# Mixer stage of a four-layer network: norms with one root per token, branch operands split tile by tile, first gate units behind the retention

**Trace summary.** How to read it: one execution, slowest core, us unless ns; L and a number is a source line. 1 busy time by engine, 2 the same in 40 slices (tenths; PEclk the granted TensorE clock), 3 DMA queues, 4 the chain that set the end, 5 groups by cost and what they waited for, 6 DMA issues and landing times.

```text
span 3351.9 us, 42265 instructions
## 1 busy us (share of the span) xinstructions
PE 3210.0 (96%) x17384; PEld 2535.2 (76%) x17384; DVE 1826.0 (54%) x2794; ACT 1161.3 (35%) x1813; POOL 155.1 (5%) x129
## 2 busy tenths in 40 slices
PE   9999899999999889999899899999999989999999
PEld 6788778887677667888677587788877757778887
DVE  3854443343677744333477745664647775556463
ACT  4533233232443424232353322432334332333232
POOL 1221000000000010000000000100010000010000
PEclk9999889999999989999899999999999999999999
DMA  4210012222112112222221122223232202222322
GB/s 174 76 40 19 16 63 100 89 100 96 51 63 73 66 51 75 89 98 91 85 75 63 35 95 97 88 84 107 84 117 69 72 26 101 88 90 86 108 83 81
DMA packets 41563, 264.89 MB, mean 79 GB/s; under 512 B 4600, under 2 KB 4984, under 8 KB 13980
## 3 DMA queue, kind: packets, MB, share of 16 engines
q1 hardware_dynamic: 41364, 262.18, 22.9%
q10 hardware_dynamic: 8, 0.01, 0.0%
HBM read 260.07 MB, written 3.42 MB: 79 GB/s over the span
## 4 chain that ended last, share of the span: by engine, by line
PE 76%; DVE 8%; ACT 4%; issue 2%; DVEq 0%; ACTq 0%; POOL 0%; POOLq 0%
PE psum L339 22%; PE psum L340 22%; PE psum L341 22%; PE psum L757 1%; PE psum L925 1%; DVE w_lo L320 1%; ACT tiles L960 1%; PE psum L934 1%; DVE tiles L988 1%; PE psum L1889 1%; PE psum L1890 1%; PE psum L1891 1%; ACT xT L818 1%; PE psum L1801 1%; ACT w_hi L312 1%
## 5 line engine op out<-in xcount | busy, mean ns | idle before, releaser
L339 PE MATMUL psum<-hi,w_hi 128*128 128x512 f32 x3672 | 1478.4, 403 | 31.5 <-DVE lo L799 13.3
L340 PE MATMUL psum<-lo,w_hi 128*128 128x512 f32 x3672 | 1457.7, 397 | 0.0
L341 PE MATMUL psum<-hi,w_lo 128*128 128x512 f32 x3672 | 1456.7, 397 | 0.0
L339 PEld LDWEIGHTS psum<-hi,w_hi 128*128 128x128 f32 x3672 | 693.0, 189 | 214.5 <-issue 16.1
L320 DVE TENSOR_TENSOR w_lo<-ring,w_hi 128x1024 fp32r<-128x1024 f32 (+1 forms) x495 | 602.5, 1217 | 432.2 <-ACT w_hi L312 432.0
L312 ACT ACTIVATE w_hi<-ring 128x1024 fp32r<-128x1024 f32 (+1 forms) x495 | 505.3, 1021 | 932.1 <-PE psum L341 872.0
L340 PEld LDWEIGHTS psum<-lo,w_hi 128*128 128x128 f32 x3672 | 693.9, 189 | 169.5 <-issue 6.1
L341 PEld LDWEIGHTS psum<-hi,w_lo 128*128 128x128 f32 x3672 | 693.1, 189 | 170.0
L730 DVE SCALAR_TENSOR_TENSOR xT<-xT,psum 128x512 f32<-128x512 f32 x96 | 65.9, 686 | 229.2 <-PE psum L341 229.2
L960 ACT ACTIVATE tiles<-tiles,small 128x256 f32<-128x256 f32 (+3 forms) x176 | 95.0, 541 | 163.2 <-DVE small L988 162.8
L1569 DVE TENSOR_TENSOR tiles<-tiles 128x512 f32<-128x512 f32 x64 | 44.3, 692 | 180.6 <-ACT tiles L1561 180.6
(11 more groups left out here) (249 smaller groups left out, 2615.5 us busy)
## 6 DMA issues: line engine op xcount, KB each, us to landing
ring<-in_weights SPq DMA_DIRECT2D x211, 1024.0 KB, 4.8
ring<-in_weights SPq DMA_DIRECT2D x28, 704.0 KB, 4.0
ring<-in_weights SPq DMA_DIRECT2D x4, 896.0 KB, 4.5
ring<-in_weights SPq DMA_DIRECT2D x3, 832.0 KB, 4.3
xT<-in_x SPq DMA_DIRECT2D x8, 256.0 KB, 5.9
tiles<-bias_repeated SPq DMA_DIRECT2D x8, 256.0 KB, 7.1
out<-xT SPq DMA_DIRECT2D x8, 256.0 KB, 2.8
held<-in_const SPq DMA_DIRECT2D x1, 1344.0 KB, 7.6
```

The source lines that it names most:

```text
L339: pe.matmul(out, hi, rhs.hi(first + at), start=(at == 0), stop=False)
L340: pe.matmul(out, hi, rhs.lo(first + at), start=False, stop=False)
L341: last = pe.matmul(out, lo, rhs.hi(first + at), start=False, stop=(at == end))
```

**Timings so far.**

| what | value |
|---|---|
| time, median of three runs | 3353.85 us |
| profiled execution: time, span | 3353.76 us, 3351.9 us |
| TensorE busy (share of the span) | 3210.0 us (96%) |
| VectorE, ScalarE busy | 1826.0 us (54%), 1161.3 us (35%) |
| chain that ended last: PE, DVE, ACT | 76%, 8%, 4% |
| granted TensorE clock, mean over the span | 0.974 |
| granted clock 2730 to 2740, 2740 to 2745, 2745 to 2750, 2750 to 2780 us | 1.00, 0.62, 0.70, 1.00 |
| DVE reciprocal of a whole tile (L1755), mean | 3.35 us |
| ACT Square (L1735), Tanh (L1737) of a whole tile, mean | 0.62, 0.62 us |
| DVE operations of the short convolution (L1853, L1855), mean | 0.75 us |

**Computes.**

```python
o_da = diff_attention(q, k, v, lam, bias_dist)
o_da = (rmsnorm(o_da, da_subln_g[l]) * (1.0 - lam_init)).reshape(B, S, DA_V_W)     # 4 heads of 128
o_ret = rmsnorm(retention(rq, rk, rv), ret_norm_g[l]).reshape(B, S, RET_V_W)       # 4 heads of 64
o_ret = o_ret * jax.nn.silu(r_g)
o_sc = sc_b * causal_dwconv(sc_c * sc_x, sc_conv_w[l], sc_conv_b[l])
gates = jax.nn.sigmoid(gate_pre + b_gate[l]).reshape(B, S, N_BRANCH, D)
y = (gates[:, :, 0] * jnp.einsum('bse,ed->bsd', o_da, w_branch_da[l])
     + gates[:, :, 1] * jnp.einsum('bse,ed->bsd', o_ret, w_branch_ret[l])
     + gates[:, :, 2] * jnp.einsum('bse,ed->bsd', o_sc, w_branch_sc[l]))
x = x + jnp.einsum('bsd,de->bse', y, w_out[l])
```

**Modification.** A norm now sums its squares per token onto the partitions (`token_sums`), takes root and reciprocal of these few columns, and spreads them over the tile again with a product (`spread_tokens`); both helpers existed already. The six norms of a mixer are one piece of work with three ticks each, in fixed places among the retention's ticks; the last norm's sums and spread stand between the products of the first gate unit. The two Tanh of the retention's gate and the multiplication behind them stand ahead of the retention (`norms.open`). The split of the branch tiles is done tile by tile, in between the retention's ticks.

```diff
 def tile_norms(k, jobs, sq, th, factors, banks, ready):
-            pe.matmul(k.bank(banks[n % 2]), k.c(jobs[n][1]), sq[n % 2], start=True, stop=True).then_inc(mean_done, 1)
...
-            if jobs[n][4] is not None:
-                act.activation(th[n], jobs[n][4], ACT.Tanh, scale=0.5).then_inc(tanh_done, 1)
...
-            act.activation(sq[(n - 1) % 2], k.bank(banks[(n - 1) % 2]), ACT.Sqrt, bias=k.eps(1e-6)).then_inc(root, 1)
...
-            ch.then(dve.reciprocal(rs, rs))
...
+    def sums(pe, n):
+        pe.wait_ge(squared, n + 1)
+        if n >= 2:
+            pe.wait_ge(finished, n - 1)
+        token_sums(pe, k.bank(banks[n % 2]), sq[n % 2], k.c(jobs[n][1])[:, 0:P:P // jobs[n][2]]).then_inc(sums_done, 1)
+
+    def spread(pe, n):
+        pe.wait_ge(inverse, n + 1)
+        spread_tokens(k, pe, k.bank(banks[n % 2]), values[n % 2], jobs[n][2]).then_inc(spread_done, 1)
+
+    def tensor(pe, t):
+        n, step = t // 3, t % 3
+        if step == 0:
+            sums(pe, n)
+        elif step == 1:
+            spread(pe, n)
+
+    def scalar(act, t):
+        n, step = t // 3, t % 3
+        if step == 0:
+            ready(act, n)
...
+            act.activation(sq[n % 2], jobs[n][0], ACT.Square).then_inc(squared, 1)
+        elif step == 1:
+            act.wait_ge(sums_done, n + 1)
+            v = slice(0, TB * jobs[n][2])
+            act.activation(values[n % 2][:, v], k.bank(banks[n % 2])[:, v], ACT.Sqrt, bias=k.eps(1e-6)).then_inc(root, 1)
...
+    def vector(dve, t):
+        n, step = t // 3, t % 3
+        o, mean, w, gain, factor, gate = jobs[n]
+        if step == 1:
+            dve.wait_ge(root, n + 1)
+            dve.reciprocal(values[n % 2][:, 0:TB * w], values[n % 2][:, 0:TB * w]).then_inc(inverse, 1)
+        elif step == 2:
+            ch = chains[0]
+            dve.wait_ge(spread_done, n + 1)
+            last = dve.scalar_tensor_tensor(out=o, in0=o, scalar=gain if factor == 1.0 else factors[:, n:n + 1],
+                                            in1=k.bank(banks[n % 2]), op0=ALU.mult, op1=ALU.mult)
...
+    def open_scalar(act, t):
+        for m, n in enumerate(gated):
+            act.activation(th[m], jobs[n][5], ACT.Tanh, scale=0.5).then_inc(tanh_done, 1)
...
 def gated_branches(...):
-                k.product(pe, k.bank(2 + b), n + b, h)
+                k.product(pe, k.bank(2 + b), n + b, h, between=between if t == 0 and b == 0 else None)
...
-        if d == 0:
-            for i in range(DT):
-                src_ready(act, i)
-                act.activation(branch.hi(i), src[i], ACT.Copy).then_inc(src_hi, 1)
...
-            split_tiles_lo(dve, src, branch, src_hi, src_lo)
...
 def second_block(...):
+    jobs = [(k.tile(a), "mean128", 1, k.v("subln_g", l), 1.0 - LAM_INIT[l], None) for a in range(4)]
+    jobs += [(k.tile(12 + a), "mean64", 2, k.v("ret_g", l), 1.0, k.tile(18 + a)) for a in range(2)]
+    norms = tile_norms(k, jobs, tiles(26, 28), tiles(40, 42), k.small[:, 44:48], (0, 1), norm_ready)
+
+    def last_norm(pe, at):
+        if at == 3:
+            norms.sums(pe, 5)
+        if at == 6:
+            norms.spread(pe, 5)
...
+    src_split = split_work(k, tiles(0, 4) + tiles(12, 14) + tiles(20, 22), branch, src_ready, order=[0, 1, 2, 3, 6, 7, 4, 5])
+    gates = gated_branches(k, l, n, h, rstd, src_split.out_lo, branch, tiles(4, 12), k.tile(14, 3), tiles(17, 20), last_norm)
+    norm_at = [0, 1, 2, 2, 3, 4, 4, 5, 6, 6, 7, 8, 11, 12, 13]
+    schedule = ticks(turn) + [(norms.open, 0)] + \
+        behind(ret, [(conv, lambda u: 2 * u), (norms, lambda u: norm_at[u] if u < 15 else ret.ticks),
+                     (src_split, lambda u: (3, 5, 7, 9, 10, 12, 14, ret.ticks)[u])])
+    schedule = [e for e in schedule if e not in [(norms, t) for t in (15, 16, 17)] + [(src_split, 7)]]
+    schedule += [(Work(18, None, norms.scalar, norms.vector), t) for t in (15, 16, 17)] + [(src_split, 7)]
...
-    schedule += ticks(ret_norms) + gate_ticks[:-1] + splits[:-1] + gate_ticks[-1:] + splits[-1:] + ticks(o.early)
+    schedule += gate_ticks[:-1] + splits[:-1] + gate_ticks[-1:] + splits[-1:] + ticks(o.early)
```

More of the change, by code:

```diff
@@ L1716, in tile_norms @@
 def tile_norms(k, jobs, sq, th, factors, banks, ready):
[L1720 to L1727, removed]
-            pe.matmul(k.bank(banks[n % 2]), k.c(jobs[n][1]), sq[n % 2], start=True, stop=True).then_inc(mean_done, 1)
-    def scalar(act, n):
-        if n < N:
+    squared, sums_done, root, inverse, spread_done, tanh_done, opened, chain, finished = (k.sem() for _ in range(9))
@@ new lines, in tile_norms @@
+    gated = [n for n, job in enumerate(jobs) if job[5] is not None]
+    values = [k.small[:, 64 + 8 * n:72 + 8 * n] for n in range(2)]
+    def sums(pe, n):
[6 more added lines that the diff above has]
+        spread_tokens(k, pe, k.bank(banks[n % 2]), values[n % 2], jobs[n][2]).then_inc(spread_done, 1)
@@ L1732, in scalar @@
+    def tensor(pe, t):
[7 more added lines that the diff above has]
+        if step == 0:
             ready(act, n)
             if n >= 2:
-                act.wait_ge(finished, n - 1)
+                act.wait_ge(sums_done, n - 1)
             act.activation(sq[n % 2], jobs[n][0], ACT.Square).then_inc(squared, 1)
-            if jobs[n][4] is not None:
-                act.activation(th[n], jobs[n][4], ACT.Tanh, scale=0.5).then_inc(tanh_done, 1)
@@ L1738, in scalar @@
-        if n >= 1:
-            act.wait_ge(mean_done, n)
-            act.activation(sq[(n - 1) % 2], k.bank(banks[(n - 1) % 2]), ACT.Sqrt, bias=k.eps(1e-6)).then_inc(root, 1)
[L1742 to L1750, removed]
-            ch = chains[0]
-            o, mean, gain, factor, gate = jobs[n - 1]
-            rs = sq[(n - 1) % 2]
-            dve.wait_ge(root, n)
-            ch.then(dve.reciprocal(rs, rs))
-            last = dve.scalar_tensor_tensor(out=o, in0=o, scalar=gain if factor == 1.0 else factors[:, n - 1:n], in1=rs,
-                                            op0=ALU.mult, op1=ALU.mult)
+        elif step == 1:
+            act.wait_ge(sums_done, n + 1)
+            v = slice(0, TB * jobs[n][2])
+            act.activation(values[n % 2][:, v], k.bank(banks[n % 2])[:, v], ACT.Sqrt, bias=k.eps(1e-6)).then_inc(root, 1)
@@ new lines, in tile_norms @@
+    chains = [None]
+    def vector(dve, t):
[5 more added lines that the diff above has]
+        elif step == 2:
+            ch = chains[0]
+            dve.wait_ge(spread_done, n + 1)
+            last = dve.scalar_tensor_tensor(out=o, in0=o, scalar=gain if factor == 1.0 else factors[:, n:n + 1],
+                                            in1=k.bank(banks[n % 2]), op0=ALU.mult, op1=ALU.mult)
@@ L1758, in vector @@
             if gate is not None:
-                ch(last)
-                dve.wait_ge(tanh_done, n)
-                ch.then(dve.scalar_tensor_tensor(out=gate, in0=th[n - 1], scalar=1.0, in1=gate, op0=ALU.add, op1=ALU.mult))
+                ch.then(last)
+                dve.wait_ge(opened, gated.index(n) + 1)
                 last = dve.scalar_tensor_tensor(out=o, in0=gate, scalar=0.5, in1=o, op0=ALU.mult, op1=ALU.mult)
             last.then_inc(finished, 1)
-    w = Work(N + 1, tensor, scalar, vector)
@@ L1766, in tile_norms, with open_vector @@
-    w.finished = finished
+    def open_scalar(act, t):
+        for m, n in enumerate(gated):
+            act.activation(th[m], jobs[n][5], ACT.Tanh, scale=0.5).then_inc(tanh_done, 1)
+    def open_vector(dve, t):
+        chains[0] = Chain(dve, chain)
+        for m, (o, mean, w, gain, factor, gate) in enumerate(jobs):
+            if factor != 1.0:
+                chains[0].then(dve.tensor_scalar(factors[:, m:m + 1], gain, factor, None, ALU.mult))
+        for m, n in enumerate(gated):
+            dve.wait_ge(tanh_done, m + 1)
+            dve.scalar_tensor_tensor(out=jobs[n][5], in0=th[m], scalar=1.0, in1=jobs[n][5], op0=ALU.add, op1=ALU.mult).then_inc(opened, 1)
@@ L1767, in tile_norms @@
+    w = Work(3 * len(jobs), tensor, scalar, vector)
+    w.open = Work(1, scalar=open_scalar, vector=open_vector)
+    w.finished, w.sums, w.spread = finished, sums, spread
     return w
@@ L1860, in short_conv, with gated_branches @@
     return w
-def gated_branches(k, l, first, h, factor, src, src_ready, branch, out, gt, part):
-    src_hi, src_lo, scaled, tanh_done, chain, read, made = (k.sem() for _ in range(7))
+def gated_branches(k, l, first, h, factor, src_lo, branch, out, gt, part, between):
+    scaled, tanh_done, chain, read, made = (k.sem() for _ in range(5))
     ks = [range(0, 4), range(4, 6), range(6, 8)]
@@ L1899, in scalar @@
             return
-        if d == 0:
-            for i in range(DT):
-                src_ready(act, i)
-                act.activation(branch.hi(i), src[i], ACT.Copy).then_inc(src_hi, 1)
-        else:
+        if d >= 1:
             act.wait_ge(read, 3 * d)
@@ L2228, in diff_ready, with norm_ready @@
             act.wait_ge(turn.copied, 2)
[L2230 to L2240, removed]
```

(14 more changed lines are left out.)

**Forecast.** TensorE, then VectorE, was taken to set the pace in the changed stretch. Branch products 3 us earlier, against 7 us of TensorE waits, made 4 us a layer later, 8 for both: 3361 us, likely between 3347 and 3370.

**Effect.** Run time went up by 0.74%.

The change makes the kernel slower: 3383.67 us median (five runs, 3369.66 to 3384.95) beside 3353.85 us before, 29.8 us more; the ratio of the runs is put at 1.0074, with a 95% interval of 1.0057 to 1.0092.

What follows compares the result with a forecast made beforehand.

Steps and rivals of the forecast that it cites:

- 7 us of waits a layer: TensorE's waits among the norms: about 2.9 us for first sums, 1.0 for first spread, about 3 for later spreads.
- Retention is TensorE work without a gap; behind it VectorE's reciprocals set the pace.: Before the change: retention keeps TensorE busy 26.3 us, then VectorE's reciprocals (3.35 us each), norms and splits delay branch products.
- forecast was 19.7: Retention's end to first branch product: 16.9 us of gate products, plus 2.8 for the last norm.
- The norms cost TensorE more, in its own chain.: In the retention: a norm's sums cost TensorE 0.9 us and a two-head spread 1.9, against mean products of 1.05.
- The table load that the forecast put ahead of the first sums: Retention's start: first sums stand behind a table load, two Tanh and a Square, about 2.9 us together.
- the forecast's own alternative: ScalarE and VectorE run far enough ahead that TensorE hardly waits: 3 us a layer won, kernel at 3348 us.
- the price of the retention with the norms in it, 32.5 us: TensorE's retention after the change: 22.1 + 4 x 1.9 + 2.8 = 32.5 us, in place of 26.3.
- halved the spread's time: Eight spread records, 2.08 us at half clock in the profile, were taken as about 1.0 us at full clock.

**Why the prediction was wrong.**

The main cause of the slowdown is TensorE's clock in the retention. The change puts short products and short waits between the retention's products, and the granted clock falls from 1.00 to 0.50 (2.4 to 1.2 GHz) for 29 to 46 us of each mixer. Half of that time is lost, 14 to 23 us, against 3 to 4 us that the change wins. From the first transpose of the retention's values to the first branch product, "the stretch", a mixer took 58.0 and 57.2 us before, 69.2 and 68.5 us after, and 69.2 and 76.1 us in a second profile of the change: 22.5 and 30.1 us more in all, where the medians of the times differ by 29.8 us, and by 27.2 us in a second series. The same instructions in the same order, with 17 us more at half clock, took 7.6 us longer; and nine unused wide products, put where TensorE only waited, took 18 us of half clock and 6 us out of each mixer though they are added work. Over seven profiles of the change and its variants the stretch followed the time at half clock, from 60 us with 7 us of it to 76 us with 47.

The prediction, 3361 us, had the direction right and the size wrong: 7 us forecast, 30 measured, and the range ended at 3370. The direction was luck: it rested on 7 us of waits a layer, of which 2 to 3 came, and at full clock the change would have been the faster kernel.

- "Retention is TensorE work without a gap; behind it VectorE's reciprocals set the pace." Right. After the change VectorE is busy 28.3 us in the stretch in place of 45.0, and the time from the retention's last product to the first branch product fell from 29.4 to 19.3 us; forecast was 19.7.
- "The norms cost TensorE more, in its own chain." Right at full clock, where sums, forecast at 0.9 us, took 0.79 to 0.98 us; a two-head spread, forecast at 1.9 us, took only 1.02 to 1.09. Without its half clock the change's stretch is 54 us (an estimate), 3 to 4 us less than before, so the added work alone did not make the kernel slower.
- "Then TensorE waits, 7 us a layer." Too large as a sum: 2.3 us in the first mixer (1.2 for the first squares, 1.1 for reciprocals), 3.2 us in the second. The table load that the forecast put ahead of the first sums does not show there; one stands behind them, ahead of the first root. That ScalarE and VectorE run far enough ahead for 3 us a layer to be won was the forecast's own alternative; at full clock it would have come out so.
- The step that failed is the price of the retention with the norms in it, 32.5 us, every term of it at full clock: that the retention keeps its clock was assumed without a reason. From its first product to its last it took 49 and 48 us, of which 31 and 27 us at half clock; the waits of 2 to 3 us are in this. The prediction halved the spread's time because the row it came from, in a layer norm, ran at half clock, and did not ask why. A warning stood in the profile before: in that layer norm, behind a wait of 1.8 us, the clock went from 0.98 to 0.50 among the records of `token_sums`, and stayed there through them although they kept TensorE busy:

```profile
1632.00:1636.00 4.00, 4.00 (x21) 4.00 (x20) 0.35 (x1) 1.76 (x3) 0.00 (x0) 0.50 0.97 399
```

What brings the clock down was tested by parts, and two kinds of fall have to be told apart. At the retention's start waits take part. In all five mixers where TensorE, at full clock, waited 1.2 us for the squares of the first norm, the clock fell within 2 us of that wait's end, in one of them with wide products for the sums; in the four mixers where the wait was filled with work it did not fall there. A wait alone is not enough even there: with the norms begun later, TensorE in one mixer waited 1.2 us for another operand, and the clock held. Further on the short records take part. With wide products in place of the sums, or of sums and spreads, the clock once at 1.00 stayed there in all four mixers, through a wait of 1.2 us at the third norm (these kernels leave out the norms' values, and ran once each). With the short ones it fell again, between the second norm and the fifth, in all eight mixers where it stood at 1.00 at some time between the first norm and the fourth; in two of them just behind a wait of 1.3 us, in six with no wait longer than 0.3 us in the 7 us before. Short records do not do it each time: with the start filled and the convolution moved, the clock held through four norms, and the last two norms of the change ran at 1.00 in three of four mixers. With the nine wide products alone the kernel took 3365.0 us, with the convolution moved as well 3364.0, with the norms begun later 3388.8, where the change had taken 3383.7 and 3379.6. What decides how long half clock lasts is left open.

The Trainium skill, "TensorE: Matmul & The Clock Gate", section "A second HAM failure mode: psum-queue depth-cycling", tells of a kernel in which TensorE paused briefly and often between groups of matmuls and its clock went to and fro between the two levels. The traces here agree in that the clock fell with no wait longer than 1.3 us in the retention; they differ in that six falls had hardly a pause before them. Its section "HAM oscillation — how this bites in real kernels" counts as lost half of the time at the lower level; the trace agrees roughly where TensorE sets the pace, 17 us more at half clock having cost 7.6 us between two executions of the change.

**What to carry to other kernels.**

Before short products and handshakes with other engines are put into a dense run of TensorE work, look up the granted clock in the places where the same code already runs. Here it stood at 0.50 in the layer norm that used the helpers, and it went to 0.50 in the retention too, for the retention's own products as well as for the helpers'. Price such a change twice, once at full clock (here 3 to 4 us won a mixer) and once with the neighbourhood at half clock (14 to 15 us lost). A trace that shows TensorE busy is no sign that the clock holds, and the order of events has to be read from fine windows: a wait that stands beside a fall can have begun after it. Work taken off VectorE (17 us a mixer) was worth nothing here, because TensorE lost its clock for it. Filling TensorE's waits with unused wide products returned 6 us a mixer, and still did not beat the norms of before, with one wide product each.

**What the runs showed of the hardware.**

- The same instructions in the same order had the clock at half for 29 us in one execution and 46 us in another, in the same mixer. The times of the change scatter by 15 us (3369.66 to 3384.95), where the kernel before stayed within 0.5 us in its first five runs; in a later series the kernel before scattered too, from 3342.86 to 3370.01 us.
- A busy TensorE did not keep the clock up, nor bring it back by itself. In the kernel with the norms begun later, the clock fell after 7.6 us in which TensorE was busy without a pause, and over a stretch of 76.20 us with TensorE busy for 73.17 it stood at half for 47.
- With one wide product in place of eight records of `token_sums`, a wait of 1.2 us at the third norm left the clock at 1.00, in four mixers of four; with the short records, and the start filled, it fell just behind a wait of 1.3 us at the same place, in two of two.
- Sixteen spread records of 64 rows took 1.02 us at full clock, no longer than eight of 128 rows (1.16 us in the run with the start filled), and not twice as long.
